# Where the memory norm's gain row stands in the Sync queue: ahead of or behind the stores of folded values

## The chip, the cores and the metric

The kernel runs on the 8 cores of one Trainium2 chip. Each core takes one element of the batch and computes the whole layer for it; the cores exchange nothing. The metric is the device time in microseconds (us) of the slowest core.

## What is computed

One layer of a streaming encoder, for 2048 tokens of width 1024: token mixing by two groups of attention heads, cross-attention into 256 fixed memory tokens, and a squared-ReLU MLP. Every sub-layer stands between two RMS norms, and the norm behind it multiplies by a gain row before the result is added to the residual:

```python
h = rmsnorm(x, g_mix_pre)
...                                   # two head groups, forgetting and chunked attention
x = x + rmsnorm(y @ w_out, g_mix_post)
h = rmsnorm(x, g_mem_pre)
mem_n = rmsnorm(mem, g_mem_kv)
y = memory_cross_attention(h, mem_n, w_mq, w_mk, w_mv, w_mo)
x = x + rmsnorm(y, g_mem_post)
h = rmsnorm(x, g_ff_pre)
y = square(relu(h @ w_ff1)) @ w_ff2
x = x + rmsnorm(y, g_ff_post)

def memory_cross_attention(h, mem_n, w_mq, w_mk, w_mv, w_mo):     # 4 heads of 256
    q, k, v = h @ w_mq, mem_n @ w_mk, mem_n @ w_mv
    return softmax(q @ k.T / 16) @ v @ w_mo                       # by head
```

## The kernel before

The tokens are worked through in four blocks of 512 (`I` from 0 to 3), each in four tiles of 128 rows (`t`). One long list of units, `SEQ`, is woven from several streams by a hand-written string of letters (`ORDER`); every engine runs its own share of the units in that one order, and semaphores tie them together. So an engine that waits for one unit also holds back all that stand behind it in its list, of other streams too. While block `I` goes through its output projection, its memory attention and its MLP, the attention of block `I + 1` is woven in between.

The memory keys and values are the same for all tokens, so they are folded into weights once. Units `kw` (16 of them) make the folded key weight from `w_mq` and the keys, and units `vw` (16) make the folded value weight from the values and `w_mo`. Each folded weight has two halves of 1 MB in bf16. Block 0 reads them where they were made, in weight buffers in SBUF (the four keys in `DIRECT`). For the blocks behind it they are stored to DRAM (`folded_k`, `folded_v`) by `store_folded` on the Sync queue and loaded again by the GpSimd queue (`pool_program`). The semaphores `fold0` to `fold3` tell that a store has landed; whoever writes next into such a buffer waits for them (`slab_free`).

The units of block 0's memory part are `sc` (scores; their exponentials by ScalarE at L1073), `pn` (normalisation by VectorE, L1426 and L1431), `pt` (transposes, L896), `op` (output product: eight matmuls into a PSUM bank, sum of squares by ScalarE at L1047, product with the gain row by VectorE at L1403, which frees the bank) and `ob` (scale and residual, VectorE L1419). The mix part has the same `op` and `ob` units with its own gain row.

All gain rows of blocks 0 to 2 go through one buffer, `gbc`, 128 partitions by 1024 f32, which is loaded in three parts (columns 0 to 511, 512 to 767, 768 to 1023), each with a semaphore. In every block it holds the mix row, then the memory row, then the MLP row. A part may be loaded when the last product that reads the old row there is done (semaphore `dv_pg`). These loads are issued by the Sync engine, whose program is a fixed list: each wait in it holds back everything behind it.

In this list block 0 has: the loads of the input and of the mix row; `store_folded`, which for each of the four halves waits until all its 8 folded units are evacuated and then stores it; the memory row, each part behind the last mix product; two loads of the third block's input (`load_xs(2, t)`, which wait for the last reader of the buffer that they fill); the MLP row.

In the order of `SEQ`, the last mix product (`op`, tile 3) stands before the 4th of the 16 `vw` units; the 8th `vw` unit closes the first half and the 16th the second; the first product of the memory part stands behind the 16th. The two halves of `w_mo` that the `vw` units read are loaded by the GpSimd queue; the second is asked for when tile 3's first mix product is through TensorE.

In the profile TensorE's matmuls of nearly all dense products have line L714. `bank<-wsl,fkT` are the `vw` units (two matmuls each), and `bank<-actT,wcq` are projections of the queries of the chunked attention, one unit of eight matmuls, of which the weave puts one ahead of the place in question and the next ones behind it.

Of the kernel before, what the change touches and what calls it, by code (L numbers as in the profile page):

```python
# [20 lines left out]
DIRECT = [(kind, 0, h) for kind in ("q", "mo") for h in range(2)]  # L21
# [64 lines left out]
def attn_items(I, kind):  # L86
    if kind == "fox":
        return [(e, j) for j in range(4 * I + 4) for e in range(2)]
    return [(e, j) for j in range(max(0, 4 * I - 4), 4 * I + 4) for e in range(2)]
# [206 lines left out]
def folded_of(u):  # L296

    return ("q" if u[0] == "kw" else "mo", 0, u[1])
# [195 lines left out]
def build():  # L494
# [182 lines left out]
    def xr(I, t):  # L677
        return (xres_last if I == NSB - 1 else xres)[:, t, :]

    def xs_buf(J, t):  # L680
        return xres[:, t, :] if J == 0 else xsecond[t] if J == 1 and t >= 2 else xstage[t % 2]

    def xs_ready(J, t):
        if J == 0:
            return d[f"xf{t}"], 16
        if J == 1 and t >= 2:
            return d[f"xt{t}"], 16
        return d[f"xs{t % 2}"], 16 * (1 if J == 1 else 2 * J - 2 + t // 2)

    def slab_buf(key):  # L690
        return wsl[slab_at[key][0]]

    def slab_sem(key):
        b, uses = slab_at[key]
        return d[f"w{b}"], 16 * uses
# [478 lines left out]
    def spilled(key):  # L1174
        return d[f"fold{DIRECT.index(key)}"], 16
# [372 lines left out]
    def sp_program(eng):  # L1548
        sp = Once(eng)

        def load_xs(J, t):
            if J == 2 and t < 2:
                sp.wait_ge(s["dv_xn"], n["dv_xn", ("mix", 1, t)])
                before = T["last_of"].get(EX)
                if before is not None:
                    end = T["slab_end"][before]
                    sp.wait_ge(s[end[0]], n[end])
                    if before in DIRECT:
                        sp.wait_ge(*spilled(before))
            elif J >= 2:  # L1560
                sp.wait_ge(s["dv_xn"], n["dv_xn", ("mix", J - 1, t + 2) if t < 2 else ("mix", J, t - 2)])
            rows = slice((4 * J + t) * 128, (4 * J + t + 1) * 128)
            eng.dma_start(out=xs_buf(J, t), in_=x_d[rows, :]).then_inc(xs_ready(J, t)[0], 16)

        def load_xr(I, t):
            eng.dma_start(out=xr(I, t), in_=x_d[(4 * I + t) * 128:(4 * I + t + 1) * 128, :]).then_inc(d[f"xr{t}"], 16)

        def load_gbc(dram, part):
            c0, c1 = GBC_PARTS[part]
            eng.dma_start(out=gbc[:, c0:c1], in_=dram[:, c0:c1]).then_inc(d[f"gbc{part}"], 16)  # L1570

        def store_folded():
            for key in DIRECT:
                for u in SEQ:
                    if u[0] in ("kw", "vw") and folded_of(u) == key:
                        sp.wait_ge(s[T["ev"][u]], n[T["ev"][u], u])
                kind, _, h = key
                eng.dma_start(out=folded_d[kind][h].rearrange("p (k n) -> p k n", n=512), in_=slab_buf(key)).then_inc(spilled(key)[0], 16)

        for t in range(4):  # L1580
            eng.dma_start(out=xres[:, t, :], in_=x_d[t * 128:(t + 1) * 128, :]).then_inc(d[f"xf{t}"], 16)
        eng.dma_start(out=cf32[:], in_=consts_d[:, 0:256]).then_inc(d["cf"], 16)
        sp.wait_ge(d["fq3"], 16)
        for t in range(4):
            load_xs(1, t)
        sp.wait_ge(*slab_sem(("in", 0, "ck")))
        eng.dma_start(out=RT, in_=relt_d).then_inc(d["RT"], 16)
        sp.wait_ge(*slab_sem(("in", 0, "cv")))
        sp.wait_ge(s["dv_xn"], n["dv_xn", ("mix", 1, 3)])
        for mt in range(2):  # L1590
            eng.dma_start(out=memx[mt], in_=mem_d[mt * 128:(mt + 1) * 128, :]).then_inc(d[f"mem{mt}"], 16)
        for part in range(3):
            load_gbc(g_mix_post_d, part)
        for I in range(NSB):
            if I == 0:
                store_folded()
            elif I + 2 < NSB:
                sp.wait_ge(s["pe_f2"], n["pe_f2", (I - 1, 3, 1, 3)])
                sp.wait_ge(s["dv_pg"], n["dv_pg", (I, "mix", 3, 1)])
                for t in range(2):  # L1600
                    load_xs(I + 2, t)
            if I + 1 < NSB:
                for site, dram in (("mix", g_mem_post_d), ("mem", g_ff_post_d)):
                    for part in range(3):
                        sp.wait_ge(s["dv_pg"], n["dv_pg", (I, site, 3, min(part, 1))])
                        load_gbc(dram, part)
                    if I == 0 and site == "mix":
                        for t in range(2):
                            load_xs(2, t)
            if I + 2 < NSB:  # L1610
                for t in range(2, 4):
                    load_xs(I + 2, t)
            if I == NSB - 2:

                sp.wait_ge(s["pe_pv"], n["pe_pv", (I + 1, "fox", 3) + attn_items(I + 1, "fox")[-1]])
                for t in range(4):
                    load_xr(I + 1, t)
                sp.wait_ge(s["pe_pv"], n["pe_pv", (I + 1, "chk", 3) + attn_items(I + 1, "chk")[-1]])
                eng.dma_start(out=gbc_last, in_=g_mix_post_d).then_inc(d["gbc_last"], 16)
                sp.wait_ge(s["dv_pg"], n["dv_pg", (I + 1, "mix", 3, 1)])  # L1620
                eng.dma_start(out=gbc_last, in_=g_mem_post_d).then_inc(d["gbc_last"], 16)
            row = g_mix_post_d if I + 2 < NSB else g_ff_post_d
            if I + 1 < NSB:
                for part in range(2):
                    sp.wait_ge(s["dv_fg"], n["dv_fg", (I, part + 1, 2)])
                    load_gbc(row, part)
            for t in range(4):
                rows = slice((4 * I + t) * 128, (4 * I + t + 1) * 128)
                c0 = 0
                if (I, t) == LAST:  # L1630
                    sp.wait_ge(s["dv_fh"], n["dv_fh", LAST])
                    eng.dma_start(out=out_d[rows, 0:512], in_=xr(I, t)[:, 0:512]).then_inc(d["st_half"], 16)
                    c0 = 512
                sp.wait_ge(s["dv_fo"], n["dv_fo", (I, t)])
                eng.dma_start(out=out_d[rows, c0:D], in_=xr(I, t)[:, c0:D]).then_inc(d[f"st{t}"], 16)
                if t == 0 and I + 1 < NSB:
                    sp.wait_ge(s["dv_fg"], n["dv_fg", (I, 3, 2)])
                    load_gbc(row, 2)
            if I + 2 < NSB:
                for t in range(4):  # L1640
                    sp.wait_ge(d[f"st{t}"], 16 * (I + 1))
                    load_xr(I + 1, t)
        for t in range(4):
            sp.wait_ge(d[f"st{t}"], 16 * NSB)
        sp.wait_ge(d["st_half"], 16)
# [6 lines left out]
    with es:  # L1652
        block = es.enter_context(nc.Block())
        block.tensor(pe_program)
        block.scalar(act_program)
        block.vector(dve_program)
        block.gpsimd(pool_program)
        block.sync(sp_program)
# [38 lines left out]
```

## Time and profile before

| | |
|---|---|
| median of 3 runs | 1061.09 us (1059.98 to 1062.77) |
| profiled execution | 1062.64 us, its span 1061.1 us |
| spans of the 8 cores | 1045.9 to 1061.1 us |
| TensorE matmul busy | 1005.9 us, 95% of the span |
| ScalarE busy | 602.1 us, 57% |
| VectorE busy | 543.4 us, 51% |
| GpSimd busy | 94.5 us, 9% |
| chain that ended last | 79% TensorE, 7% ScalarE, 6% transfers |

The profile is of one execution. Its span runs from the first to the last instruction of the slowest core; the execution's own time is 1.54 us longer. Sync has no busy time in it, since issuing a transfer and waiting count as none. With 95% TensorE is the engine to look at, and the question of a change is which of its pauses it opens or closes.

### The profile page before, as it was taken

The numbers are of one execution on the slowest core, as the hardware profiler recorded it, in microseconds if no ns is written. First come the engines' busy times: TensorE is split into PE (matmuls) and PEld (weight loads), VectorE is DVE, ScalarE is ACT, GpSimd is POOL, SyncE is SP. The second block draws the span as 40 slices with busy tenths as digits, with TensorE's granted clock in tenths as the row PEclk, the third lists the DMA queues.
The fourth block names the chain that finished last, engine by engine and source line by source line (L and its number), as shares of the span: only waits on it lengthen the run. The fifth ranks groups of instructions, "written<-read, shape, count | busy, mean of one in ns | idle before, by whom it ended". The sixth has DMA issues, their size and how long they took to land.

```text
span 1061.1 us, 23815 instructions; the slowest of 8 cores (1045.9 to 1061.1 us)
## 1 busy us (share of the span) xinstructions
PE 1005.9 (95%) x7824; PEld 590.5 (56%) x7824; DVE 543.4 (51%) x1313; ACT 602.1 (57%) x1494; POOL 94.5 (9%) x131
## 2 busy tenths in 40 slices
PE   4799989989999999999999999999999999999997
PEld 2345644444446776454444777444444666664686
DVE  3436676376654334558555323655547564375313
ACT  3432666776554456698455336799967655444212
POOL 4000100000100000001101000000000010110000
PEclk9999999999999999999999999999999999999999
DMA  9993996878976876558996859665689787999922
GB/s 152 189 210 52 125 138 146 185 119 160 146 131 99 152 130 170 159 144 141 178 156 105 150 109 144 235 161 91 111 118 201 115 194 175 150 152 201 177 52 80
DMA packets 93653, 153.90 MB, mean 145 GB/s; under 512 B 11872, under 2 KB 78176, under 8 KB 87264
## 3 DMA queue, kind: packets, MB, share of 16 engines
q0 software_dynamic: 81008, 116.42, 69.0%
q1 hardware_dynamic: 12240, 35.79, 9.8%
q8 instruction: 67, 1.10, 0.4%
q14 instruction: 50, 0.41, 0.1%
q10 hardware_dynamic: 288, 0.19, 0.1%
HBM read 243.63 MB, written 12.58 MB: 241 GB/s over the span
## 4 chain that ended last, share of the span: by engine, by line
PE 79%; ACT 7%; DMA 6%; issue 4%; DVE 3%; POOL 0%; ACTq 0%; SPq 0%; DVEq 0%; POOLq 0%
PE bank L714 53%; PE bank L920 19%; PE bank L845 5%; ACT pt L1027 4%; PE bank L724 2%; DMA xres<-x 1%; DMA gbc<-rows 1%; DMA wsl<-w_mqT 1%; DMA wsl<-w_in 1%; DMA arena<-x 1%; ACT junk L957 1%; PE bank L857 1%; ACT arena L1073 0%; PE bank L896 0%; DVE arena L1403 0%
## 5 line engine op out<-in xcount | busy, mean ns | idle before, releaser
L714 PE MATMUL bank<-actT,wsl 128*128 128x512 bf16 x1280 | 291.5, 381 | 6.8 <-DVE qz L1296 3.6
L714 PE MATMUL bank<-wsl,actT 128*128 128x512 bf16 x928 | 218.2, 384 | 3.2 <-DVE arena L1403 1.9
L920 PE MATMUL bank<-wsl,arena 128*128 128x256 bf16 x1792 | 207.4, 273 | 0.6 <-DVE ckT L1303 0.2
L714 PEld LDWEIGHTS bank<-actT,wsl 128*128 128x128 bf16 x1280 | 121.8, 98 | 150.4 <-issue 15.7
L920 PEld LDWEIGHTS bank<-wsl,arena 128*128 128x128 bf16 x1792 | 171.5, 98 | 28.3 <-issue 5.9
L1027 ACT ACTIVATE pt<-bank,biasI 128x512 bf16<-128x512 f32 (+3 forms) x288 | 159.0, 641 | 21.4 <-PE bank L714 11.6
L714 PEld LDWEIGHTS bank<-wsl,actT 128*128 128x128 bf16 x928 | 87.1, 99 | 107.1 <-issue 16.4
L1444 DVE TENSOR_TENSOR arena<-f32p 128x512 bf16<-128x512 f32 x128 | 87.5, 690 | 96.1 <-ACT f32p L1086 95.5
L1086 ACT ACTIVATE f32p<-bank 128x512 f32<-128x512 f32 x128 | 75.7, 599 | 102.1 <-PE bank L714 94.7
L1027 ACT ACTIVATE pt<-bank,small 128x128 bf16<-128x128 f32 (+3 forms) x192 | 85.5, 529 | 55.7 <-PE bank L845 37.4
L1545 POOL DMA_DIRECT2D wsl<-w_ff x56 | 40.0, 714 | 378.7 <-PE bank L714 255.1
L1353 DVE TENSOR_TENSOR pt<-pt,cbf 128x128 bf16<-128x128 bf16 x192 | 38.4, 221 | 52.6 <-ACT pt L1027 50.1
L714 PE MATMUL bank<-qz,fkT 64*128 64x512 bf16 (+3 forms) x320 | 53.1, 349 | 8.8 <-DVE arena L1403 5.5
L1099 ACT ACTIVATE junk<-bank 128x256 bf16<-128x256 f32 x64 | 24.0, 384 | 63.2 <-PE bank L920 63.2
L1047 ACT ACTIVATE junk<-bank 128x512 bf16<-128x512 f32 x64 | 38.3, 599 | 34.8 <-PE bank L714 34.1
L1403 DVE TENSOR_TENSOR arena<-bank,gbc 128x512 f32<-128x512 f32 x48 | 33.0, 689 | 38.2 <-ACT junk L1047 29.0
L1353 DVE TENSOR_TENSOR pt<-pt,E 128x256 bf16<-128x256 bf16 (+1 forms) x120 | 30.7, 264 | 42.5 <-ACT pt L1027 40.9
L845 PEld LDWEIGHTS bank<-fv,pt 128*128 128x128 bf16 x1008 | 39.3, 98 | 21.2 <-issue 15.0
L845 PE MATMUL bank<-fv,pt 128*128 128x65 bf16 x1008 | 46.7, 194 | 4.1 <-ACT pt L1027 2.2
L724 PE MATMUL bank<-cbf,arena 128*128 128x128 bf16 x336 | 27.8, 231 | 17.6 <-DVE arena L1240 14.0
L1264 DVE TENSOR_TENSOR actT<-bank,small 128x1024 bf16<-128x1024 bf16 x32 | 38.6, 1217 | 1.7 <-PE bank L724 1.7
L1419 DVE SCALAR_TENSOR_TENSOR xres<-arena,stat,xres 128x512 f32<-128x512 f32 x48 | 33.9, 747 | 8.7 <-DMA xres<-x 4.8
(172 smaller groups left out, 1065.4 us busy)
## 6 DMA issues: line engine op xcount, KB each, us to landing
wsl<-w_ff POOLq DMA_DIRECT2D x56, 1024.0 KB, 12.5
wsl<-w_in POOLq DMA_DIRECT2D x13, 1024.0 KB, 11.7
wsl<-w_out POOLq DMA_DIRECT2D x8, 1024.0 KB, 10.2
xres<-x SPq DMA_DIRECT2D x12, 512.0 KB, 8.0
arena<-x SPq DMA_DIRECT2D x12, 512.0 KB, 10.3
out<-xres SPq DMA_DIRECT2D x12, 512.0 KB, 4.9
wsl<-folded_k POOLq DMA_DIRECT2D x5, 1024.0 KB, 6.6
wsl<-folded_v POOLq DMA_DIRECT2D x5, 1024.0 KB, 5.6
```

The source lines that it names most:

```text
L714: inst = eng.matmul(out, lhsT=l, rhs=r, start=(first and i == 0), stop=(last and i == len(pairs) - 1))
L724: inst = eng.transpose(b[:, c, :], xn[:, c * 128:(c + 1) * 128], ident_bf)
L845: inst = eng.matmul(O[:, t * VW:t * VW + 65], lhsT=pt_of(u)[:, t * 128:(t + 1) * 128], rhs=vt[:, 2 * m + e, 0:65], start=(j == first and t ...
L920: inst = eng.matmul(b[:, c0:c0 + 256], lhsT=arena[:, kg * 16 + i, t * 128:(t + 1) * 128], rhs=wt[:, i, :], start=(opens and i == 0), stop= ...
L1027: eng.activation(out=pt_of(u)[:, n0:n1], in_=bank_of(u)[:, n0:n1], func=AF.Exp, bias=bias, scale=1.0).then_inc(s["ac_ex"], 1)
L1047: eng.activation(out=junk[:, 0:512], in_=bank_of(u)[:, :], func=AF.Square, accum_out=post_col(site, t, h)).then_inc(s["ac_ps"], 1)
L1086: eng.activation(out=rl[:], in_=bank_of(u)[:, :], func=AF.Relu).then_inc(s["ac_rl"], 1)
L1264: eng.tensor_tensor(out=dst[:, :, t * 128:(t + 1) * 128], in0=b, in1=gb, op=ALU.mult).then_inc(s["dv_tr"], 1)
L1353: inst = eng.tensor_tensor(out=P[:, c0:c0 + w], in0=P[:, c0:c0 + w], in1=mk, op=ALU.mult)
L1419: inst = eng.scalar_tensor_tensor(out=xs, in0=op_tmp(("op", I, site, t, h)), scalar=post_col(site, t, 4), in1=xs, op0=ALU.mult, op1=ALU.add)
L1444: eng.tensor_tensor(out=arena[:, f, :], in0=rl[:], in1=rl[:], op=ALU.mult).then_inc(s["dv_f1"], 1)
L1545: eng.dma_start(out=slab_buf(key), in_=slab_src(key)).then_inc(slab_sem(key)[0], 16)
```

## The change

`store_folded` now takes the kind. The two stores of folded query weights (`"q"`) stay ahead of the memory norm's row; the two of folded values (`"mo"`) go behind its three loads, ahead of the two loads of the third block's input. Nothing else is changed: no other engine's program, no buffer, no transfer's size.

```diff
-        def store_folded():
-            for key in DIRECT:
+        def store_folded(kind):
+            for key in [x for x in DIRECT if x[0] == kind]:
                 for u in SEQ:
                     if u[0] in ("kw", "vw") and folded_of(u) == key:
                         sp.wait_ge(s[T["ev"][u]], n[T["ev"][u], u])
...
             if I == 0:
-                store_folded()
+                store_folded("q")
             elif I + 2 < NSB:
...
                         sp.wait_ge(s["dv_pg"], n["dv_pg", (I, site, 3, min(part, 1))])
                         load_gbc(dram, part)
                     if I == 0 and site == "mix":
+                        store_folded("mo")
                         for t in range(2):
                             load_xs(2, t)
```

## Rows read from the trace of the kernel before

**Rows 1.** The page's chain that ended last, by line: share of the span

```profile
PE bank L714 53%; PE bank L920 19%; PE bank L845 5%; ACT pt L1027 4%; PE bank L724 2%; DMA xres<-x 1%; DMA gbc<-rows 1%; DMA wsl<-w_mqT 1%; DMA wsl<-w_in 1%; DMA arena<-x 1%; ACT junk L957 1%; PE bank L857 1%; ACT arena L1073 0%; PE bank L896 0%; DVE arena L1403 0%
```

**Rows 2.** Spans and mean granted TensorE clock of the cores

```profile
core 0: 1061.1 us, clock 0.992
...
core 6: 1058.5 us, clock 0.996
core 7: 1060.5 us, clock 0.996
```

**Rows 3.** Timeline of Sync, core 0: start, us, line, transfer, count

```profile
182.89 14.80 SPq L1578 DMA_DIRECT2D folded_v<-wsl  x2
197.79 1.97 SPq L1570 DMA_DIRECT2D gbc<-rows  x3
201.64 0.80 SPq L1563 DMA_DIRECT2D arena<-x  x2
```

**Rows 4.** Timeline of VectorE, core 0: last mix and first memory product; in brackets idle before

```profile
178.40 0.69 DVE L1403 TENSOR_TENSOR arena<-bank,gbc 128x512 f32<-128x512 f32 x1 [0.31 <-ACT junk L1047]
...
210.07 0.69 DVE L1403 TENSOR_TENSOR arena<-bank,gbc 128x512 f32<-128x512 f32 x1 [6.61 <-DMA gbc<-rows]
```

**Rows 5.** Waits of VectorE, core 0, 195 to 215 us: total, times, longest

```profile
DVE arena L1403 <- DMA gbc<-rows: 8.8, 2, 6.6
```

**Rows 6.** Timeline of ScalarE, core 0: sum of squares of the first memory product

```profile
203.85 0.66 ACT L1047 ACTIVATE junk<-bank 128x512 bf16<-128x512 f32 x1
```

**Rows 7.** Timeline of TensorE, core 0, 213 to 222 us

```profile
213.86 0.37 PE L714 MATMUL bank<-qz,fkT 64*128 64x512 bf16 x1 [2.51 <-DVE arena L1403]
215.52 0.60 PE L714 MATMUL bank<-qz,fkT 64*128 64x384 bf16 x2 [1.29 <-DVE arena L1403]
...
216.93 4.60 PE L714 MATMUL bank<-wsl,actT 128*128 128x512 bf16 x16
```

**Rows 8.** Stretches of core 0: us, busy of PE, PEld, DVE, ACT, POOL, granted clock, DMA, GB/s

```profile
214.00:217.00 3.00, 1.71 (x20) 1.15 (x20) 3.00 (x9) 0.89 (x3) 0.00 (x0) 0.75 1.13 224
217.00:222.00 5.00, 5.00 (x35) 2.32 (x34) 3.73 (x10) 3.86 (x9) 0.00 (x0) 0.81 0.91 152
```

**Rows 9.** TensorE, core 0: the chunked-query projections around the place

```profile
187.61 1.89 PE L714 MATMUL bank<-actT,wcq 128*128 128x512 bf16 x8
...
222.16 1.90 PE L714 MATMUL bank<-actT,wcq 128*128 128x512 bf16 x8
...
237.48 1.89 PE L714 MATMUL bank<-actT,wcq 128*128 128x512 bf16 x8
```

**Rows 10.** The same projections on core 3

```profile
179.11 1.89 PE L714 MATMUL bank<-actT,wcq 128*128 128x512 bf16 x8
...
209.75 1.89 PE L714 MATMUL bank<-actT,wcq 128*128 128x512 bf16 x8 [0.21 <-DVE arena L1403]
...
224.71 1.89 PE L714 MATMUL bank<-actT,wcq 128*128 128x512 bf16 x8
```

**Rows 11.** The same projections on core 7

```profile
183.59 1.89 PE L714 MATMUL bank<-actT,wcq 128*128 128x512 bf16 x8
...
220.80 1.90 PE L714 MATMUL bank<-actT,wcq 128*128 128x512 bf16 x8
...
236.13 1.89 PE L714 MATMUL bank<-actT,wcq 128*128 128x512 bf16 x8
```

**Rows 12.** Timeline of GpSimd's queue, core 0: second half of the output weight

```profile
174.06 0.87 POOL L1545 DMA_DIRECT2D wsl<-w_mo  x1 [25.49 <-PE bank L714]
```

**Rows 13.** Transfers issued on core 0, 173 to 180 us: size, us to landing

```profile
wsl<-w_mo POOLq DMA_DIRECT2D x1, 1024.0 KB, 9.5
```

**Rows 14.** TensorE, core 0: first reader of that half

```profile
186.29 0.59 PE L714 MATMUL bank<-wsl,fkT 128*128 128x512 bf16 x2
```

**Rows 15.** A stretch of core 0 during that load, columns as in rows 8

```profile
180.00:182.00 2.00, 2.00 (x22) 1.11 (x20) 2.00 (x4) 0.18 (x1) 0.87 (x1) 1.00 1.22 200
```

**Rows 16.** The page's queues: packets, MB, share of the 16 engines' span

```profile
q1 hardware_dynamic: 12240, 35.79, 9.8%
```

## The prediction

> **What bounds the kernel now.** I began with the chain of work that ended last, in the page. Most of it is TensorE's matmuls; the only transfer of a gain row on it is the group `gbc<-rows` with 1% of the span, some 11 us [rows 1]. The reader is to see there that time comes back only where TensorE itself stood still, and that one of the few such places belongs to the buffer whose loads are moved. The spans of the cores come next, since the time is the slowest core's: core 0 sets it, core 7 is 0.6 us behind, core 6 is 2.6 us behind [rows 2]. Then Sync's own instructions around the change [rows 3]: the two stores of folded values are the entry "x2" at 182.89, of which the second begins at about 197.4 (182.89 + 14.80, less the 0.33 of one issue); the three parts of the memory norm's row are issued from 197.79 on, right behind it. What the row has to wait for by its data is the last mix product on VectorE, which starts at 178.40 and takes 0.69 us [rows 4]. So the buffer is free at 179.1 and is filled from 197.8: 18.7 us pass in which Sync only waits for the folded values.
>
> Who pays for that is in the same rows: VectorE's first product with the new row starts at 210.07, 6.61 us idle before it, put down to the transfer. ScalarE's sum of squares of the same bank was done by 203.85 + 0.66 = 204.5 [rows 6], so without the transfer the product would have started at 204.6. In TensorE's list [rows 7] the banks that VectorE did not free stop it twice: 2.51 us before 213.86 and 1.29 us before 215.52, both ended by a product of that line. The clock falls as well: after these pauses the granted share is 0.75 and 0.81 in two stretches that follow [rows 8], a mixture of its two levels, 1.2 and 2.4 GHz; the 16 matmuls from 216.93 take 4.60 us where twice the 1.89 us of 8 such matmuls [rows 9] is 3.8 at most.
>
> **How much of it is recoverable: read from the cores, not from one core's idle times.** Not all of the 8.8 us that VectorE waits for the row [rows 5] is a loss; a later product waits behind a normalisation whose own input comes late. The eight cores run the same instructions, and the row comes late by different amounts on each. The measure is the distance from the start of one chunked-query projection (`actT,wcq`), ahead of this place, to the next one, behind it. On core 3 it is 209.75 - 179.11 = 30.64 us [rows 10]; core 1 gives 30.63 too, although both have VectorE waiting for the transfer. Two cores with the same figure in spite of different waits: this is the floor at which the row costs nothing. Core 0 has 222.16 - 187.61 = 34.55 us [rows 9], so 3.91 above the floor; core 7 has 220.80 - 183.59 = 37.21 [rows 11], 6.57 above. From this projection to the one after it core 3 takes 14.96 us, core 0 15.32 and core 7 15.33: another 0.36 us that the late cores lose [rows 9 to 11]. In all core 0 loses 4.3 us and core 7 6.9; the same subtraction on all eight (24 such rows, of which the first core's, the fourth's and the last's are shown) gives 4.3, 0, 1.0, 0, 3.1, 1.8, 3.0 and 6.9 us.
>
> At this place the Trainium skill has a rule too: TensorE: Matmul & The Clock Gate, Part 1, says that an idle array drops to half its clock and gets the full one back only after sustained work. By that rule, the trace agrees: the shares of 0.75 and 0.81 stand right behind the two pauses [rows 8]. Without a clock that falls core 0 would have lost the pauses alone, 3.8 us less the 0.4 that core 3 has too, and not 4.3.
>
> **The change, part by part.** *The two query stores* stay where they were, and cost nothing new. *The row's three loads* (columns 0 to 511, 512 to 767, 768 to 1023, half a megabyte together) now follow them. Sync waits for the mix product before each and issues from about 178.1 to 181, at the cost seen now: 1.97 us for three [rows 3]. They land, at the landing time seen at the place they leave (210.07 - 197.79 = 12.3 us), by 193.5, which is 11 us ahead of the first product at 204.6. Cover is ample: the row would have to land 11 us later than under the load of today's place before it costs anything. Gain on core 0: 4.3 us. *The two value stores* come behind the loads. The first is ready at 182.89, when the loads are issued; the second waits for the last folded values until about 197.4 as before [rows 3]. So they move by 0 to 0.5 us. Queued behind them are the two loads of the third block's input; these are issued at 201.64 [rows 3], 1.9 us after the row's loads have left the queue (197.79 + 1.97), because they also wait for the last reader of their buffer; with the stores done at 197.7 they wait for it still. That costs nothing. POOL's queue is not touched: its loads that need the value stores landed go into the two buffers that the memory output products read, so they wait for those products anyway.
>
> *What the earlier transfer collides with.* The second half of the memory output weight is issued on POOL's queue at 174.06, lands 9.5 us later at 183.6, and its first reader on TensorE starts at 186.29: 2.7 us of slack on core 0 [rows 12 to 14]. The row's half megabyte now shares the engines with it. How much that delays the weight no row shows. Lower bound nothing, as a load off that place cannot make it worse than now if the engines have room. Upper bound: the whole half megabyte goes ahead of it, 0.52 MB at the 200 GB/s of the stretch 180 to 182, whose engines are full [rows 15], 2.6 us. By the Sync queue's own total, 9.8% of 1061.1 us for 35.79 MB [rows 16], half a megabyte is 1.5 us, and I take this, as it is the same queue. At 1.5 and at 2.6 us core 0 still has slack, so the cost is 0; a core with less slack could stall, by no more than the 2.6, and I allow 0.1 us for it in the time.
>
> The Trainium skill's page DMA: Bandwidth & Descriptors, section Issuing engines are not separate DMA queues, speaks against the change here: transfers of Sync and of GpSimd end on the same 16 engines and interleave, so the row cannot be moved for nothing. The full engines of that stretch agree. By the rule alone the weight would be up to 2.6 us late and the gain would stay; by the row of the Sync queue it is 1.5 us late with the same result.
>
> **Sum.** The profiled execution took 1062.64 us, 1.54 us more than its span of 1061.1. Core 0 goes to 1061.1 - 4.3 = 1056.8; core 6, the next, to 1058.5 - 3.0 = 1055.5, core 7 to 1060.5 - 6.9 = 1053.6. The slowest is then core 0 still, and this execution would take 1058.3. The median of the runs, 1061.09, is 1.55 us below the profiled time, so its slowest core was probably a little less late. The four cores that end late lose 4.3, 3.1, 3.0 and 6.9 us, 4.3 in the mean; because another core can become the slowest afterwards, I take 4.0 off, add the 0.1, and get 1061.1 - 3.9 = 1057.2 us. Behind this place nothing is tied to absolute time: weights are asked for when TensorE has finished with a buffer, and the stores follow VectorE, so an earlier TensorE moves all of it.
>
> **The rivals.** A measurement of this kernel can tell about 0.3%, 3.2 us, from no change.
>
> *Rival 1: the loss is given back or was smaller in the usual execution.* For it: on cores 1 and 3 the row's lateness cost nothing, and the maximum over eight cores follows the unluckiest; if the slowest core in the unprofiled runs lost like core 5 or 2 (1.8 or 1.0 us), the gain is 1 to 3 us. Eight cores that run closer together also ask for memory at the same time. Against it: the three cores nearest the end lose 3.0 us or more. Time: 1058.0 to 1060.5, say 1059.5.
>
> *Rival 2: the collision with the output weight takes the place of the wait removed.* TensorE would stop before the first folded-value product of the second half (186.29). It begins to cost at a delay of 2.7 us. If the transfer is as long again from the point where the row joins it (183.6 - 178.1 = 5.5 us), the stall is 2.8 us and the gain left 1.2: 1059.9, no change. It decides for a slower kernel from a delay of 2.7 + 4.0 + 3.2 = 9.9 us on, which would be nearly the row's present landing time under full engines (12.3). Time: 1064.5. Against it: the bound from the amount of data was 2.6 us, under the 2.7 at which it begins.
>
> *Rival 3: the row's wait was not what held TensorE, the bank of another product was.* Then the floor of core 3 would be chance, and the time stays at 1061. Against it: both pauses end with the products that wait for the row.
>
> **How the numbers follow.** Forecast as worked out (gain above 3.2 us): 0.62. Rival 1: 0.24. Rival 2 in its mild form: 0.06, and in the form that makes the kernel slower: 0.04. Rival 3: 0.04. So faster 0.62, within 0.3% 0.34, slower 0.04. The range reaches from core 7's kind of loss (6.9 us, less the spread of the cores: 1055.0) up to rival 1's end, 1060.6; the forecast's own range is 1055.0 to 1057.9.
>
> **What would show it.** In the changed kernel: the row's loads issued near 178 on Sync, between the query and the value stores; no idle time of VectorE put down to `gbc<-rows` near 205; no pause of TensorE above 1 us between 210 and 216, a granted clock of 1.00 there; 30.6 us between the two projections on every core, and 15.0 to the next; and the output weight's first reader no later than 186.3 on core 0's time. The prediction is wrong if TensorE waits for `wsl<-w_mo`, or if the 30.6 us appear and the end does not move.

## The result and the profile after

| | before | changed |
|---|---|---|
| median of 19 runs | 1059.98 us (1057.88 to 1063.51) | 1058.45 us (1055.02 to 1212.33) |
| ratio | | 0.9972, 95% interval 0.9960 to 0.9983 |
| span of the profiled execution | 1061.1 us | 1056.8 us |

The ratio is taken without the executions in which one die ran at a lower clock (1212.33 is one of them), and it is not the quotient of the two medians, which are 1.5 us apart. It is 0.28% or 3.0 us of the median before: faster beyond its interval, and just under the 0.3% that the prediction set as the bound.

The chain that ended last, by line, in the page after:

```profile
PE bank L714 52%; PE bank L920 19%; PE bank L845 4%; ACT pt L1027 4%; DMA arena<-x 2%; PE bank L724 1%; DMA wsl<-w_mo 1%; DMA wsl<-w_mqT 1%; DMA wsl<-w_in 1%; DMA xres<-x 1%; ACT junk L957 1%; PE bank L857 1%; ACT junk L1047 1%; PE bank L896 0%; DVE arena L1403 0%
```

`gbc<-rows`, 1% in [rows 1], is gone from it, and `wsl<-w_mo`, which was not in it, stands there with 1%. One wait is gone and one of another transfer has come in; how large each is, the timelines tell, since the shares are rounded and the two pages show different cores. The slowest core is now core 4, whose timelines of Sync, GpSimd's queue and TensorE follow, with the landing time of what was issued from 173 to 180 us and the stretches behind:

```profile
178.07 1.95 SPq L1570 DMA_DIRECT2D gbc<-rows  x3
182.86 17.36 SPq L1578 DMA_DIRECT2D folded_v<-wsl  x2
204.16 0.81 SPq L1563 DMA_DIRECT2D arena<-x  x2
```

```profile
174.02 0.87 POOL L1545 DMA_DIRECT2D wsl<-w_mo  x1 [23.37 <-PE bank L714]
```

```profile
wsl<-w_mo POOLq DMA_DIRECT2D x1, 1024.0 KB, 14.5
gbc<-rows SPq DMA_DIRECT2D x1, 256.0 KB, 8.2
gbc<-rows SPq DMA_DIRECT2D x2, 128.0 KB, 8.8
```

```profile
188.81 0.59 PE L714 MATMUL bank<-wsl,fkT 128*128 128x512 bf16 x2 [2.39 <-DMA wsl<-w_mo]
...
190.13 1.89 PE L714 MATMUL bank<-actT,wcq 128*128 128x512 bf16 x8
```

```profile
214.50 0.45 PE L714 MATMUL bank<-qz,fkT 64*128 64x384 bf16 x2 [0.63 <-DVE arena L1403]
...
220.77 1.89 PE L714 MATMUL bank<-actT,wcq 128*128 128x512 bf16 x8 [0.23 <-DVE arena L1403]
```

```profile
205.00:212.00 7.00, 7.00 (x34) 3.19 (x33) 2.32 (x8) 4.03 (x14) 0.00 (x1) 1.00 1.05 194
212.00:216.00 4.00, 3.37 (x37) 1.94 (x35) 2.87 (x9) 3.06 (x11) 0.87 (x1) 1.00 1.09 255
216.00:222.00 6.00, 5.43 (x39) 2.67 (x37) 4.91 (x12) 5.72 (x13) 0.00 (x0) 1.00 1.01 165
```

The row is issued at 178.07 (197.79 in [rows 3]) and lands within 9 us, some 20 us ahead of its first reader. The longest pause of TensorE between 210 and 216 us is 0.63 us, and the granted clock of the three stretches is 1.00 (0.75 and 0.81 in [rows 8]). The distance between the two chunked-query projections is 220.77 - 190.13 = 30.64 us, and on all eight cores it is 30.63 to 30.66; before it was 30.63 to 37.21, 32.97 in the mean. So the wait is gone everywhere. But the second half of the output weight, issued at the same time as on core 0 before (174.02 against 174.06 in [rows 12]), takes 14.5 us instead of the 9.5 of [rows 13], and TensorE stands for 2.39 us ahead of its first reader, which now starts at 188.81. This pause costs its own length and no clock, which is granted at 1.00 from 187 to 200 us. By the prediction's own words, "wrong if TensorE waits for `wsl<-w_mo`", this sign of being wrong has appeared.

The first product of the memory part on that core is released by ScalarE, no longer by the transfer:

```profile
207.23 0.69 DVE L1403 TENSOR_TENSOR arena<-bank,gbc 128x512 f32<-128x512 f32 x1 [1.25 <-ACT junk L1047]
```

### The profile page after: what moved, and what is told of

Its sections match the earlier page's. It is cut to its first block, busy times and chain, and to the rows that moved or that the text cites. A ratio compares the mean times of both kernels' runs of the same rounds, so it can differ in the third digit from the quotient of the medians.

```text
span 1056.8 us, 23815 instructions; the slowest of 8 cores (1046.0 to 1056.8 us)
## 1 busy us (share of the span) xinstructions
PE 1001.6 (95%) x7824; PEld 588.8 (56%) x7824; DVE 543.8 (51%) x1313; ACT 602.5 (57%) x1494; POOL 94.5 (9%) x131
## 4 chain that ended last, share of the span: by engine, by line
PE 79%; ACT 8%; DMA 6%; issue 4%; DVE 2%; ACTq 0%; POOL 0%; SPq 0%; DVEq 0%; POOLq 0%
PE bank L714 52%; PE bank L920 19%; PE bank L845 4%; ACT pt L1027 4%; DMA arena<-x 2%; PE bank L724 1%; DMA wsl<-w_mo 1%; DMA wsl<-w_mqT 1%; DMA wsl<-w_in 1%; DMA xres<-x 1%; ACT junk L957 1%; PE bank L857 1%; ACT junk L1047 1%; PE bank L896 0%; DVE arena L1403 0%
## 5 line engine op out<-in xcount | busy, mean ns | idle before, releaser
L714 PE MATMUL bank<-actT,wsl 128*128 128x512 bf16 x1280 | 291.9, 382 | 7.2 <-DVE qz L1296 3.7
L714 PE MATMUL bank<-wsl,actT 128*128 128x512 bf16 x928 | 214.1, 379 | 2.5 <-DVE arena L1403 1.2
L714 PEld LDWEIGHTS bank<-actT,wsl 128*128 128x128 bf16 x1280 | 121.8, 98 | 151.3 <-issue 16.9
L1027 ACT ACTIVATE pt<-bank,biasI 128x512 bf16<-128x512 f32 (+3 forms) x288 | 159.3, 642 | 20.9 <-PE bank L714 11.6
L714 PEld LDWEIGHTS bank<-wsl,actT 128*128 128x128 bf16 x928 | 86.2, 98 | 104.0 <-issue 11.5
L714 PE MATMUL bank<-qz,fkT 64*128 64x512 bf16 (+3 forms) x320 | 52.5, 348 | 5.1 <-DVE arena L1403 1.9
```

The costliest lines, as they stand in the source:

```text
L714: inst = eng.matmul(out, lhsT=l, rhs=r, start=(first and i == 0), stop=(last and i == len(pairs) - 1))
L1027: eng.activation(out=pt_of(u)[:, n0:n1], in_=bank_of(u)[:, n0:n1], func=AF.Exp, bias=bias, scale=1.0).then_inc(s["ac_ex"], 1)
```

## The experiments

There were three jobs on two chips. The kernels of one job ran on the same chip and are measured against the same runs of the kernel before. The theory is that the row no longer costs anything in its new place, and what is missing from the bound is the output weight, late because the row shares the engines with it. The rivals are that this lateness is chance, and that the gain was never larger.

Two figures are used. One is the mean, over the executions that the ratio uses, of the span of the slowest core, with its standard error (differences below are of the unrounded means). The other is read from the eight cores of each profile: how long the weight took to land, and whether TensorE waited for it.

| job, kernel | executions | slowest core, us | weight lands, us, mean of 8 (range) | cores that wait for it |
|---|---|---|---|---|
| 1 before | 32 | 1061.6 ± 0.5 | | |
| 1 changed (e1) | 9 | 1059.5 ± 0.6 | 10.95 (8.4 to 12.6) | 3 |
| 1 between (e2) | 10 | 1059.5 ± 0.8 | 10.05 (8.7 to 12.2) | 0 |
| 1 behind the weight (e3) | 11 | 1057.9 ± 0.5 | 9.86 (8.6 to 11.1) | 0 |
| 1 no row (e4) | 10 | 1057.5 ± 0.3 | 10.29 (8.5 to 12.1) | 0 |
| 2 before | 13 | 1059.7 ± 0.6 | | |
| 2 changed (e5) | 6 | 1056.0 ± 0.4 | 11.30 (8.5 to 14.0) | 3 |
| 2 behind the weight (e6) | 5 | 1055.2 ± 0.2 | 9.77 (8.7 to 11.1) | 0 |
| 2 row later (e7) | 6 | 1065.9 ± 0.8 | 9.39 (8.4 to 10.5) | 0 |
| 2 extra megabyte (e8) | 6 | 1065.4 ± 0.4 | 15.85 (8.3 to 20.9) | 6 |
| 3 before | 26 | 1059.0 ± 0.5 | | |
| 3 changed (e9) | 10 | 1056.6 ± 0.5 | 11.09 (9.0 to 13.0) | 2 |
| 3 between (e10) | 12 | 1055.7 ± 0.3 | 10.12 (9.2 to 11.8) | 0 |
| 3 behind the weight (e11) | 12 | 1056.4 ± 0.5 | 9.74 (8.4 to 12.2) | 0 |

**The changed kernel, three times more.** No edit.

> The changed kernel once more, beside the others. Theory A (the row's wait is gone, and part of the gain goes to the second half of the output weight, which now lands later and stops TensorE on one or two cores): 2 to 4 us less than before; 30.6 us between the two chunked-query projections on all eight cores; the weight lands 10 to 13 us after its issue, and TensorE waits for it on one to three cores, up to 2.5 us. Rival B (the wait is gone and the collision is chance that has nothing to do with the row): the same time, but the weight lands in 9 to 10 us as in the kernel before.

> The changed kernel again, as the measure for the three beside it. Theory A (the row ahead of the stores removes its wait on every core; what is left below the bound is the second half of the output weight, late on some cores): 2 to 3 us less than before, 30.6 us between the projections, TensorE waits for the weight on one to three cores by 0.3 to 2.5 us.

> The changed kernel as the measure for the two beside it: 2 to 4 us less than before; the output weight's second half lands 11 us after its issue in the mean of the cores, and TensorE waits for it on two to four cores.

Ratios 0.9969 (0.9946 to 0.9993), 0.9963 (0.9946 to 0.9981) and 0.9982 (0.9969 to 0.9996): gains of 2.2, 3.8 and 2.4 us in the slowest core. With the profile after that makes four profiles, 32 cores: the projections 30.63 to 30.67 us apart on all of them, the weight in 11.15 us in the mean and up to 14.5, and 10 cores that wait for it, 8.4 us together. Of the 64 cores of the kernel before and of all experiments in which the row is not issued beside the weight, none waits and the mean is 9.86 us, at most 12.2. So with the row beside it the weight lands 1.3 us later in the mean, with a standard error of 0.1 taken from the means of the profiles, and that is not chance. The waits fall on late cores: all ten are among the 15 cores whose weight is issued at 171.0 us or later, and in each of the four profiles the slowest core has one, of 2.4, 0.5, 0.8 and 0.9 us. Here is the line of waits of TensorE on the slowest core of e9 (total, times, longest):

```profile
PE bank L714 <- DMA wsl<-w_mo: 0.9, 1, 0.9
```

**The bound: no row at all.** Here the memory norm's row of the first block is left out: it isn't loaded, and the product uses the mix row.

```diff
-            return gbc, 3 * I + i + 1
-        return (gbc, 3 * I + 1) if site == "ff" else (gbc_last, i + 1)
+            return gbc, max(3 * I + i, 1)
+        return (gbc, 3 * I) if site == "ff" else (gbc_last, i + 1)
...
-                    for part in range(3):
+                    for part in range(3 if I or site == "mem" else 0):
```

> The kernel before without the memory norm's row in the first block: it isn't loaded, and the first block's memory output is multiplied by the mix row that is still in the buffer. This is the bound of what any place for this load can give. Theory A: 4 us less than before (3.5 to 4.5), 30.6 us between the projections, weight in 9 to 10 us. If it gives only what the changed kernel gives (2.8 us), the collision costs nothing in the end and the forecast's gain was too large for another reason.

Ratio 0.9952 (0.9933 to 0.9972), 4.2 ± 0.5 us in the slowest core. The forecast had read 4.0 from the trace. The changed kernel stood at 2.2 ± 0.7 in the same job, so 2.0 ± 0.6 us of the bound were missing there. The bound was measured in this one job. In the third job the two versions below in which no core waits for either transfer gained 2.6 ± 0.7 and 3.3 ± 0.5 us, so it may be smaller there. The first projection distance is 30.98 to 31.00 us, where 30.6 was expected, and the next is 14.60, in sum the 45.6 of the floor (30.64 + 14.96).

**The row behind the landing of the weight.**

```diff
                 store_folded("q")
+                sp.wait_ge(*slab_sem(("mo1", 1)))
```

> As the changed kernel, but Sync waits for the second half of the output weight to land before it issues the row, so the two never share the engines. Theory A: row issued at about 183.6, no wait for the weight beyond what the kernel before has, 30.6 us between the projections, 4 us less than before. Rival B: the same as the changed kernel.

> The row behind the landing of the output weight's second half, repeated because one round of five left it 1.6 us below the changed kernel at an error of some 0.7. Theory A: 3.5 to 4.5 us less than before in the mean of the slowest cores, 1 to 2 less than the changed kernel, no wait for the weight. Rival B (the collision costs nothing, the difference was chance): the same as the changed kernel within 0.5 us.

> The row behind the landing of the weight: two jobs gave 1.6 and 0.7 us less than the changed kernel in the mean of the slowest cores. Theory A: again 0.5 to 1.5 us less, no wait for the weight on any core. Rival B: no difference.

Sync's timeline and the weight's landing on the slowest core of e6, and there the first product of the memory part:

```profile
185.14 1.28 SPq L1570 DMA_DIRECT2D gbc<-rows  x3
186.88 10.69 SPq L1578 DMA_DIRECT2D folded_v<-wsl  x2
```

```profile
wsl<-w_mo POOLq DMA_DIRECT2D x1, 1024.0 KB, 11.1
```

```profile
204.57 0.69 DVE L1403 TENSOR_TENSOR arena<-bank,gbc 128x512 f32<-128x512 f32 x1 [1.24 <-ACT junk L1047]
```

The row is issued 7 us later than in the changed kernel, when the weight is in (173.93 + 11.1), and is still in time. No core waits for either, in three profiles (24 cores, against 10 of 32 in the changed kernel). So the waits for the weight need the row beside it, which is what the theory says. The time: 0.9960, 0.9958 and 0.9976 of before; against the changed kernel of the same job 1.6 ± 0.7, 0.7 ± 0.4 and 0.2 ± 0.7 us less in the slowest core, weighted 0.8 ± 0.3. The sign held three times, the size shrank each time, and the last falls short of the 0.5 to 1.5 us expected. So this version is at least as good as the changed kernel and probably 0.5 to 1 us better; that it is better is not beyond doubt.

**The row between the two value stores.** `store_folded` takes the halves as well:

```diff
                 store_folded("q")
+                store_folded("mo", (0,))
...
-                        store_folded("mo")
+                        store_folded("mo", (1,))
```

> The row is issued behind the first value store (ready at about 182.9) and ahead of the second. Theory A: the output weight is in before most of the row moves and lands 9 to 10 us after its issue, no wait for it; the row lands by about 193 to 196, still ahead of its first reader at 204.6; 4 us less than before, so 1 us less than the changed kernel. Rival B: the same time as the changed kernel. Rival C (a place behind one store is already late, since the store's megabyte goes ahead of the row on the queue): a wait for the row stays on some cores and the gain is 1 to 3 us.

> The row between the two value stores, repeated because its first five rounds left it at the changed kernel's time with an error of 0.8 us, although no core waited for the weight. Theory A: 0.5 to 1.5 us less than the changed kernel, weight in about 10 us, no wait for it, the projections 30.6 to 30.8 us apart. Rival (the store's megabyte beside the row costs what the collision gives back): the same as the changed kernel.

Ratios 0.9976 (0.9952 to 1.0000) and 0.9964 (0.9946 to 0.9982). The row is issued at 182.35 or later on the cores where the weight is issued at 173, beside its last microseconds or behind its landing instead of beside its middle; no wait for the weight in 16 cores, distances 30.62 to 30.77. Against the changed kernel 0.0 ± 1.0 and 0.9 ± 0.5 us less. The first was inconclusive; the second lies in the expected 0.5 to 1.5 us, but less than two standard errors from nothing.

**The row later still.** The kernel before, with the row behind the two loads of the third block's input:

```diff
+                if I == 0:
+                    for t in range(2):
+                        load_xs(2, t)
                 for site, dram in (("mix", g_mem_post_d), ("mem", g_ff_post_d)):
...
-                    if I == 0 and site == "mix":
-                        for t in range(2):
-                            load_xs(2, t)
```

> The kernel before with the row behind the two loads of the third block's input as well, so issued at about 202.5 instead of 197.8 and with a megabyte ahead of it. If the row's lateness is what costs time, every core now pays: about 4 to 8 us more between the two projections than the kernel before, none at the floor of 30.6, and 3 to 6 us more in time. If the time does not hang on the row (the rival that another product's bank holds TensorE), nothing changes.

Ratio 1.0059 (1.0040 to 1.0078), 6.2 ± 1.0 us slower, where 3 to 6 were expected. The waits of VectorE and two projections of TensorE on its slowest core:

```profile
DVE arena L1403 <- DMA gbc<-rows: 15.9, 2, 14.4
```

```profile
187.79 1.89 PE L714 MATMUL bank<-actT,wcq 128*128 128x512 bf16 x8
...
230.21 1.90 PE L714 MATMUL bank<-actT,wcq 128*128 128x512 bf16 x8
```

42.42 us apart here, 39.27 to 43.02 on the eight cores, where the kernel before had 30.63 to 37.21. Five microseconds of later issue and a megabyte ahead of it cost 8 us more in the mean, the upper end of what was expected. The time hangs on when the row lands, so rival 3 of the prediction (another product's bank holds TensorE) is out.

**A larger dose of the collision.** The changed kernel with 1 MB copied within DRAM (into `extra_d`, a tensor added for it) on Sync's queue right ahead of the row:

```diff
+                    if I == 0 and site == "mix":
+                        sp.wait_ge(s["dv_pg"], n["dv_pg", (0, "mix", 3, 0)])
+                        eng.dma_start(out=extra_d, in_=mem_d).then_inc(d["extra"], 16)
                     for part in range(3):
```

> The changed kernel with a copy of 1 MB in DRAM issued on the same queue right ahead of the row, as a larger dose of the collision. Theory A: the output weight's second half lands 3 to 6 us later than in the changed kernel, TensorE waits for it on all or nearly all cores, by 1 to 4 us, and the projections behind stay 30.6 us apart as long as the row lands before 204.6; the gain over the kernel before is gone. Rival B (transfers on Sync's queue do not slow those on GpSimd's): the weight's landing and the time stay as in the changed kernel.

Ratio 1.0052 (1.0036 to 1.0068), 9.4 us above the changed kernel of its job: more than was expected, and the gain is gone as expected. On core 0, the slowest (`L715` is L714 with one line more ahead of it):

```profile
wsl<-w_mo POOLq DMA_DIRECT2D x1, 1024.0 KB, 20.8
gbc<-rows SPq DMA_DIRECT2D x1, 256.0 KB, 16.9
gbc<-rows SPq DMA_DIRECT2D x2, 128.0 KB, 17.8
```

```profile
195.91 1.01 PE L715 MATMUL bank<-wsl,fkT 128*128 128x512 bf16 x2 [8.73 <-DMA wsl<-w_mo]
```

The weight takes 15.85 us in the mean of the cores (11.30 in e5), and six of eight wait, 1.6 to 8.9 us. Two cores, 4 and 7, do not: there the weight took 8.3 and 9.2 us. The projections, expected 30.6 us apart, are 30.64 to 31.82: on core 0 the granted clock is 0.61 from 196 to 200 us, behind its pause of 8.73 us. So Sync's transfers do slow those of GpSimd's queue, and late cores pay most.

## Why the prediction came out as it did

- *What bounds, and the place.* Right. The wait was on the chain, has left it, and moving the row the other way cost 6.2 us.
- *The floor read from the cores.* Right: 30.6 us predicted for every core, 30.63 to 30.67 measured on 32. This reading, and not the 8.8 us of idle VectorE, gave the size: with no row 4.2 ± 0.5 us were gained, where the sum had 4.0.
- *The clock.* Right as far as shown: 1.00 in the stretches where it was 0.75 and 0.81. The prediction's 0.4 us for the pause that core 3 has too is 0.63 in its trace, so of core 0's 4.3 us the pauses are 3.2 and not 3.4:

```profile
203.49 0.45 PE L714 MATMUL bank<-qz,fkT 64*128 64x384 bf16 x2 [0.63 <-DVE arena L1403]
```

- *The value stores and the input loads cost nothing.* Right. The first store is issued at 182.86 on core 4. On a core without a wait for the weight, core 0, the input loads follow the first store by 18.76 us (199.74 - 180.98), as before (201.64 - 182.89 = 18.75). They wait for their buffer, and not for the stores.
- *Nothing behind is tied to absolute time.* Right as far as shown: the distances between the later projections agree in both kernels within 0.3 us but for three stretches, where they vary from core to core (the first of them 31.7 to 34.9 us before, 31.6 to 33.0 after). Core 0 before had the 34.9, so some 3 us of its lateness came from there and not from this place.
- *The collision with the output weight: the term that was mis-sized.* The mean delay was as taken: 11.15 - 9.86 = 1.3 us, where the sum had 1.5. The step from there, "at 1.5 and at 2.6 us core 0 still has slack, so the cost is 0", failed, and with it "the output weight's first reader no later than 186.3". The slack of 2.7 us was one core's with one landing time. On all eight cores of the kernel before, the first reader starts 12.2 us after the issue, but the weight took 8.3 to 11.5 us, so core 2 had 184.41 - 172.17 - 11.5 = 0.7 us of slack, and 1.5 us of delay was enough for a wait. Its rows show the issue, the landing and the first reader, and could be read before the change:

```profile
172.17 0.88 POOL L1545 DMA_DIRECT2D wsl<-w_mo  x1 [22.13 <-PE bank L714]
```

```profile
wsl<-w_mo POOLq DMA_DIRECT2D x1, 1024.0 KB, 11.5
```

```profile
184.41 0.59 PE L714 MATMUL bank<-wsl,fkT 128*128 128x512 bf16 x2
```

The prediction allowed 0.1 us. Measured were 8.4 us over 32 cores, 0.3 us a core, and 0.5 to 2.4 (1.1 in the mean) on the slowest core of each profile, the one that sets the time. The bound of 4.2 less 1.1 is 3.1, near the 3.0 of the ratio, but with errors of 0.5 us and more on each figure this agreement proves no size: in the first job 2.0 ± 0.6 us were missing and its profile shows a wait of 0.5. The upper bound of 2.6 us on what the row itself adds is not refuted; what was left out is that the weight can be late without the row, and that both add up (last section).

- *The rivals.* Rival 2's mild form took part beside the forecast: about a quarter of the gain went to the new wait. Its strong form was reached by force: e8 delays the weight on core 0 by 20.8 - 9.5 = 11.3 us, past the 9.9 worked out, and the kernel is slower by 0.5%. Rival 1 is not borne out by the 4.2 us of the first job, but its smaller form, a loss nearer 3 us than 4 in the usual execution, is not excluded: the third job's versions without a wait gained 2.6 and 3.3.
- *The chances and the number.* The prediction had 0.62 for a gain over 0.3% and 0.34 for one within. With 0.28% the result lies just within, with an interval on both sides of the line. The measured median, 1058.45 us, lies in the range of 1055.0 to 1060.6, 1.2 above the 1057.2 forecast, but outside the forecast's own 1055.0 to 1057.9 and inside rival 1's 1058.0 to 1060.5. Some of the nearness is luck: the forecast started from 1061.09, the median of 3 runs, and the median of 19 is 1059.98, so a start 1.1 us too high covered part of a gain that was taken too large.

The Trainium skill's page DMA: Bandwidth & Descriptors, section Issuing engines are not separate DMA queues, says that transfers started by different engines interleave on the same DMA engines. The runs agree: the weight on GpSimd's queue lands 1.3 us later in the mean with the row on Sync's queue beside it, and at 15.85 us in e8.

## What to carry to other kernels

When eight cores run one program, compare the distance between two fixed instructions on all of them: the smallest value that two cores share is the floor, and what stands above it is what a late transfer costs; idle time alone counts too much. A transfer moved earlier must be weighed against the slack of what is in flight there. That slack is to be taken from the largest landing time of all cores (here 11.5 us, which left 0.7), not from one core's or the mean, because in all four profiles the slowest core was one that had drawn a large value. A position behind the critical transfer and still well ahead of the reader removes both waits.

## What had not been expected

The delay that the row causes has nearly the size of its own data in the mean (1.3 us for half a megabyte, where the estimate from the queue's total was 1.5), but it is far from even, and much of the spread is there without the row: the same weight load took 8.3 to 12.2 us on the 64 cores where the row is elsewhere, 8.4 to 14.5 with the row beside it, and 8.3 to 20.9 with another megabyte. The cores that ask later wait longer: in e8 the four whose weight was issued at 173.6 or later saw 19.1 to 20.9 us, the four that asked at 171.2 or earlier 8.3 to 15.0.

The 14.5 us of core 4 are not the row's alone. In the changed kernel the row is issued 4.05 us after the weight. By then GpSimd's queue had moved 0.02 MB on that core, against 0.22 MB on core 0 before. The stretches ahead of and around the row's issue show it, first core 4 of the changed kernel, then core 0 before (columns as in [rows 8]):

```profile
176.00:178.00 2.00, 0.82 (x4) 0.20 (x2) 0.70 (x2) 1.82 (x7) 0.00 (x0) 1.00 0.84 8
```

```profile
176.00:178.00 2.00, 0.86 (x4) 0.20 (x2) 0.66 (x2) 1.82 (x7) 0.00 (x0) 1.00 0.82 100
```

Over all cores: of the 32 with the row beside the weight, 12 had moved at most 0.22 MB at that point, and all ten waits are among these; their weight took 12.95 us in the mean, that of the other 20 took 10.08. Where the row is elsewhere the same division gives 10.67 us (19 cores) and 9.52 (45). So the row cost 2.3 us on the cores where the weight had started slowly and 0.6 on the others. This was read from the traces afterwards and no run was made to test it; why the weight starts slowly, above all on cores that ask late, stays open.
